# Which weight tiles are kept as bf16 in DRAM, and when they are stored

## The diff under test

48 tiles are kept instead of 63: 16 of them (FIRST) are stored behind their first fetch, in stage A, so that stages B, C and D read the copy, and 32 behind the second, as before. All 22 gate/up tiles and all 12 down tiles of layer 1 are kept, as before save that half of the former are stored a stage earlier; of layer 0 four gate/up tiles instead of eleven and no down tile. The feed-forward groups are two of 11 instead of 8, 8 and 6, with 12 activation buffers instead of 10 (the room comes from smaller constants, and a scan is cut into pieces of 256 columns for it). Stream 1 may hold 7 weight buffers instead of 5. The first weight tile of q waits for one block of x instead of three, and three constant loads wait for an earlier weight tile. Three constants of the scheduler's cost model change, so the order of all instructions may. The diff, without the smaller masks:

```diff
-DMA_BW = 330e3
+DMA_BW = 310e3
...
             if name != "transpose" and lt.shape[-1] == 32 and n >= 128:
-                n *= 0.5
+                n *= 0.25
...
-                d0, w = max(t + iss + 1.0, ring[e]), o.nbytes / DMA_BW
+                d0, w = max(t + (3.5 if e == "pool" else 2.0), ring[e]), o.nbytes / DMA_BW
...
-KG = (8, 8, 6)
+KG = (11, 11)
...
-                for k in range(2):
+                for k in range((n + 3) // 4):
                     m = min(4, n - 4 * k)
                     tm("d%d_%d%d%d" % (l, kg, half, k), w_down[l], np.arange(half * 512, half * 512 + 512), base + 4 * k, m)
...
-KEEP = (["o0%d%d" % (h, k) for h in range(2) for k in range(2)] + ["%s%d" % (x, p) for x in ("f", "qc", "vc", "gc") for p in range(2)] + ["gu0_%d" % j for j in range(0, 22, 2)]
-        + ["gu1_%d" % j for j in range(22)] + ["d%d_%d%d%d" % (l, kg, h, k) for l in range(2) for kg in range(3) for h in range(1 + l) for k in range(2)])
+FIRST = ["%s0" % x for x in ("f", "qc", "vc", "gc")] + ["o10%d" % k for k in range(2)] + ["gu1_%d" % j for j in range(1, 21, 2)]
+KEEP = FIRST + (["o0%d%d" % (h, k) for h in range(2) for k in range(2)] + ["gu0_%d" % j for j in range(2, 22, 5)]
+        + ["gu1_%d" % j for j in range(0, 22, 2)] + ["gu1_21"] + ["d1_%d%d%d" % (kg, h, k) for kg in range(2) for h in range(2) for k in range(3)])
...
-        pW = mkpool("wt", 10, 2048, BF16, dma=True, fifo=True, margin=0.4, caps={0: 7, 1: 5})
+        pW = mkpool("wt", 10, 2048, BF16, dma=True, fifo=True, margin=0.4, caps={0: 7, 1: 7})
...
-        pA = mkpool("af", 10, WM, BF16)
+        pA = mkpool("af", 12, WM, BF16)
...
-            if seen[name] == 2 and name in KEEP:
+            if seen[name] == (1 if name in FIRST else 2) and name in KEEP:
                 kept[name] = k = Buf("kept " + name)
...
(tables tb)  -.deps.add(early["g0"].writer)   +.deps.add(early["u1"].writer)
(wsT)        -.deps.add(early["u1"].writer)   +.deps.add(early["u0"].writer)
...
-            S.op("dve", lambda e: e.tensor_tensor_scan(out=th.ap[:, 0:nt], data0=rst[:, 0:nt], data1=th.ap[:, 0:nt], initial=0.0, op0=ALU.mult, op1=ALU.add), r=[r_id], w=[th])
+            def scan(e):
+                for lo in range(0, nt, 256):
+                    n = min(256, nt - lo)
+                    r = e.tensor_tensor_scan(out=th.ap[:, lo:lo + n], data0=rst[:, 0:n], data1=th.ap[:, lo:lo + n], initial=0.0, op0=ALU.mult, op1=ALU.add)
+                return r
+            S.op("dve", scan, r=[r_id], w=[th])
...
-        early["q0"].writer.deps.add(X[2].writer)
+        early["q0"].writer.deps.add(X[0].writer)
```

More of the change, by code:

```diff
@@ L569, in build_program @@
         pV = mkpool("vt", 6, 130, BF16)
-        pS = mkpool("st", 20, 16, F32)
+        pS = mkpool("st", 18, 10, F32)
         pM = mkpool("sm", 4, 64, F32)
@@ L578, in build_program @@
         identF = sb("identF", [16, 16], F32)
-        maskT = sb("maskT", [128, 128], F32)
-        rst = sb("rst", [128, 640], BF16)
+        maskT = sb("maskT", [128, 128], BF16)
+        rst = sb("rst", [128, 256], BF16)
         qz0 = sb("qz", [128, 16, 32], F32)
@@ L671, in setup @@
                 x = pX.get("tb%d" % kb)
-                S.op("sp", lambda e, x=x, kb=kb: e.dma_start(out=x.ap, in_=tb_d[kb]), w=[x], dma=x, nbytes=1 << 19, prio=-2.25).deps.add(early["g0"].writer)
+                S.op("sp", lambda e, x=x, kb=kb: e.dma_start(out=x.ap, in_=tb_d[kb]), w=[x], dma=x, nbytes=1 << 19, prio=-2.25).deps.add(early["u1"].writer)
                 S.op("act", lambda e, x=x, kb=kb: e.activation(out=Tb[kb][:].rearrange("p h q -> p (h q)"), in_=x.ap, func=AF.Exp), r=[x], w=[r_tab])
             x1 = pX.get("ws")
-            S.op("sp", lambda e: e.dma_start(out=x1.ap, in_=wsT_d.rearrange("p g t -> p (g t)")), w=[x1], dma=x1, nbytes=1 << 19, prio=-2.3).deps.add(early["u1"].writer)
+            S.op("sp", lambda e: e.dma_start(out=x1.ap, in_=wsT_d.rearrange("p g t -> p (g t)")), w=[x1], dma=x1, nbytes=1 << 19, prio=-2.3).deps.add(early["u0"].writer)
             S.op("pool", lambda e: e.affine_select(out=x1.ap.rearrange("p (g t) -> p g t", g=8), in_=x1.ap.rearrange("p (g t) -> p g t", g=8), compare_op=ALU.is_ge, fill=0.0, base=0,
@@ L681, in setup @@
             S.op("dve", lambda e: e.memset(rst[:], 1.0), w=[r_id])
-            S.op("dve", lambda e: e.memset(rst[:].rearrange("p (b n) -> p b n", b=5)[:, :, 0:1], 0.0), w=[r_id])
+            S.op("dve", lambda e: e.memset(rst[:, 0:129:128], 0.0), w=[r_id])
             S.op("pool", lambda e: e.memset(qz0[:], 0.0), w=[r_qz])
@@ L1079, in ffn @@
                         S.op("dve", lambda e, b=b, wd=wd, xs=xs: e.scalar_tensor_tensor(out=xs(), in0=b.ap[:, 0:wd], scalar=0.5, in1=xs(), op0=ALU.mult, op1=ALU.add), r=[b], w=[x])
-                        if layer == 1 and kg == 2 and half == 1:
+                        if layer == 1 and kg == 1 and half == 1:
                             dst = ys_d if blk == SB else y_d[(blk - 2) * 128:(blk - 1) * 128, :]
@@ L1248, in head_scan @@
                 S.op("dve", lambda e, m=m, sq=sq, s=s, o3=o3: e.tensor_reduce(out=s.ap[:, 0:m], in_=o3(sq), axis=AX.X, op=ALU.add), r=[sq], w=[s])
-                rsq(s, 0, 8, m, 128)
-                S.op("dve", lambda e, b=b, m=m, y1=y1, s=s, o3=o3: e.tensor_tensor(out=o3(y1), in0=c3(b, m), in1=s.ap[:, 8:8 + m].unsqueeze(2).broadcast_to([128, m, 128]), op=ALU.mult), r=[b, s], w=[y1])
+                rsq(s, 0, 4, m, 128)
+                S.op("dve", lambda e, b=b, m=m, y1=y1, s=s, o3=o3: e.tensor_tensor(out=o3(y1), in0=c3(b, m), in1=s.ap[:, 4:4 + m].unsqueeze(2).broadcast_to([128, m, 128]), op=ALU.mult), r=[b, s], w=[y1])
                 S.op("dve", lambda e, m=m, y1=y1, y2=y2, i0=i0, o3=o3: e.scalar_tensor_tensor(out=o3(y2), in0=g5()[:, i0:i0 + m, hs], scalar=1.0, in1=o3(y1), op0=ALU.add, op1=ALU.mult), r=[gt, y1], w=[y2])
```

## The program it belongs to

```python
# layer 0
q, k, v, zu, zv = split(rms(x) @ w_in_ab)                    # 1792 columns
x += concat([window_attention(q, k, v), chunk_gmlp(zu, zv)]) @ w_out_ab
x += (silu(rms(x) @ w_gate[0]) * (rms(x) @ w_up[0])) @ w_down[0]
# layer 1
q, f, i, g = split(rms(x) @ w_in_c)                          # 4 x 1024 columns
x += (rms_head(hgrn2_scan(q, f, i)) * sigmoid(g)) @ w_out_c
x += (silu(rms(x) @ w_gate[1]) * (rms(x) @ w_up[1])) @ w_down[1]
```

## The kernel as it stood

| what | before |
|---|---|
| median time of 3 runs | 1727.37 us |
| the profiled execution, its own time | 1732.16 us |
| its span, on the slowest core | 1730.6 us |
| TensorE matmul busy | 1618.1 us (93%) |
| VectorE / ScalarE / GpSimd busy | 1040.7 / 599.8 / 424.9 us |
| chain that ended last: TensorE / DMA | 81% / 11% |
| fetches of float32 tiles / of bf16 tiles / stores | 270 / 126 / 63 |
| share of the 16 DMA engines: q0 (GpSimd's) / q1 (SyncE's) / q10 (ScalarE's) | 61.8 / 9.1 / 2.7% |
| bytes of q1 | 55.35 MB |
| residual additions behind w_down (VectorE, L1079) | 210 of 665 ns in the mean |
| HBM read / written | 367.55 / 52.20 MB |

### Profiler output for the unedited kernel

The page is one execution under the profiler, slowest core; times in us unless marked ns, Lnnn a source line. Parts: engine busy times, 40 slices in busy tenths (PEclk is TensorE's granted clock), DMA queues, the critical chain, the costliest instruction groups (busy, mean ns, idle before and its releaser), DMA issues.

```text
span 1730.6 us, 35125 instructions; the slowest of 8 cores (1700.1 to 1730.6 us)
## 1 busy us (share of the span) xinstructions
PE 1618.1 (93%) x11767; PEld 984.0 (57%) x11767; DVE 1040.7 (60%) x2217; ACT 599.8 (35%) x1149; POOL 424.9 (25%) x747
## 2 busy tenths in 40 slices
PE   5799999999988999879998899989999989999998
PEld 3354445766556774555655666655554557756443
DVE  5575746766557775535645555577786567565443
ACT  3653314544136552233312413244341344332110
POOL 4352222211222222331312312221222221212110
PEclk9899999999999999989999999999999999999999
DMA  9679888989997796999998755657787645633642
GB/s 183 153 116 186 146 135 149 179 151 192 187 178 159 127 160 114 162 194 246 203 188 177 220 133 142 147 143 193 160 216 193 171 111 126 151 100 113 231 147 85
DMA packets 78815, 279.97 MB, mean 162 GB/s; under 512 B 8896, under 2 KB 10592, under 8 KB 78608
## 3 DMA queue, kind: packets, MB, share of 16 engines
q0 software_dynamic: 56928, 204.50, 61.8%
q1 hardware_dynamic: 15280, 55.35, 9.1%
q10 hardware_dynamic: 6432, 17.88, 2.7%
HBM read 367.55 MB, written 52.20 MB: 243 GB/s over the span
## 4 chain that ended last, share of the span: by engine, by line
PE 81%; DMA 11%; issue 3%; DVE 3%; ACT 1%; POOL 1%; ACTq 0%; DVEq 0%; SPq 0%; POOLq 0%
PE bank L1053 33%; PE bank L1073 19%; PE bank L778 9%; PE bank L1113 7%; DMA wt<-wall 5%; PE bank L1190 3%; PE bank L1144 3%; DMA wsc<-wt 1%; PE bank L769 1%; DMA sts<-X 1%; DMA X<-tb 1%; PE bank L992 1%; PE bank L927 1%; DMA nks<-p 1%; DMA wt<-cvt 1%
## 5 line engine op out<-in xcount | busy, mean ns | idle before, releaser
L1053 PE MATMUL bank<-hT,wt 128*128 128x264 bf16 (+3 forms) x4224 | 681.0, 317 | 10.1 <-DVE hT L772 4.9
L1053 PEld LDWEIGHTS bank<-hT,wt 128*128 128x128 bf16 x4224 | 410.4, 99 | 233.6 <-issue 19.7
L1073 PE MATMUL bank<-wt,af 128*128 128x512 bf16 x1452 | 338.1, 389 | 14.3 <-DMA wt<-wall 9.5
L646 POOL DMA_DIRECT2D wt<-wall x270 | 152.6, 566 | 613.9 <-PE bank L1053 174.9
L1057 ACT ACTIVATE ft<-bank 128x320 f32<-128x320 f32 (+3 forms) x264 | 122.6, 466 | 441.9 <-PE bank L1053 426.6
L1058 DVE SCALAR_TENSOR_TENSOR ft<-ft,bank 128x320 f32<-128x320 f32 (+3 forms) x264 | 137.0, 521 | 212.0 <-ACT ft L1057 211.1
L1073 PEld LDWEIGHTS bank<-wt,af 128*128 128x128 bf16 x1452 | 141.8, 100 | 185.4 <-issue 33.3
L1079 DVE SCALAR_TENSOR_TENSOR X<-bank,X 128x512 f32<-128x512 f32 (+1 forms) x210 | 138.9, 665 | 135.5 <-PE bank L1073 133.5
L1059 DVE TENSOR_TENSOR af<-ft,bank 128x320 bf16<-128x320 f32 (+3 forms) x264 | 137.3, 521 | 53.5 <-PE bank L1053 35.6
L644 POOL DMA_DIRECT2D wt<-wsc x126 | 69.0, 549 | 290.0 <-PE bank L1053 93.2
L659 POOL TENSOR_TENSOR st<-st,mhalf 128x1 f32<-128x1 f32 (+6 forms) x153 | 130.2, 852 | 20.7 <-POOL st L658 1.1
(11 more groups left out here) (205 smaller groups left out, 1628.9 us busy)
## 6 DMA issues: line engine op xcount, KB each, us to landing
wt<-wall POOLq DMA_DIRECT2D x260, 512.0 KB, 8.8
wt<-wsc POOLq DMA_DIRECT2D x120, 512.0 KB, 5.1
wsc<-wt SPq DMA_DIRECT2D x60, 512.0 KB, 9.2
X<-xin SPq DMA_DIRECT2D x18, 512.0 KB, 11.4
y<-X ACTq DMA_DIRECT2D x16, 512.0 KB, 9.5
X<-sin SPq DMA_DIRECT2D x16, 512.0 KB, 8.0
sts<-X ACTq DMA_DIRECT2D x16, 512.0 KB, 6.5
wt<-wall POOLq DMA_DIRECT2D x10, 256.0 KB, 12.1
```

Source lines behind the costliest of these rows:

```text
L646: S.op("pool", lambda e: e.dma_start(out=b.ap[:, 0:cols], in_=wall[g][:, 0:cols]), w=[b], dma=b, nbytes=512 * cols, lead=lead, prio=prio)
L1053: i = e.matmul(b.ap[:, 0:n], lhsT=w.ap[:, o + k * 128:o + k * 128 + 128], rhs=hT[st.par][:, k, lo:lo + n], start=(k == 0), stop=(k == 7))
L1073: i = e.matmul(b.ap[0:n], lhsT=act[k].ap[:, st.sl(blk)], rhs=w[k // 4].ap[:, (k % 4) * 512:(k % 4) * 512 + 512], start=(k == 0), stop=(k = ...
```

## A guess before measuring

TensorE was taken to bound the kernel nearly everywhere. 10 us of idle time back, 4 at the front and 1 from evictions, less 3 charged for float32, gave 12 us off: 1715 us, range 1692 to 1738.

## On the chip

The kernel now needs 1.2% less time.

The changed kernel takes 1708.93 us in the median against 1726.8 us before; the ratio is 0.9883, with a 95% interval of 0.9847 to 0.9919. One run at 1809.75 us, in which four cores ran at a clock of 0.91, is in this median but not in the ratio, by which the change is worth some 20 us and not the 18 us between the medians. The profiled execution took 1703.07 us, its span 1701.2 us.

A forecast was written before the change was run, and what follows sets the result against it.

The forecast's parts named there:

- TensorE's idle time is what moves: Whole kernel: TensorE's matmuls are busy 1618 of 1731 us, their number unchanged; only its 113 us of idle time can move.
- The place: From 700 to 940 us, the second stage's last feed-forward layer: 10 of about 21 us of TensorE idle time come back.
- lighter transfers: From 700 to 940 us: about 28 us of transfer fewer, taking the DMA share from 0.95 to some 0.83.
- GpSimd's queue behind a store: From 700 to 940 us: TensorE's chain meets a store landing in 19.8 us; the next fetch and norm wait behind it.
- Float32 in the second half: After 940 us: thirty fetches turn from bf16 to float32, about 39 us more transfer at lower DMA share; 3 us charged.
- The start: First 100 us, holding 33 us of TensorE idle time: starting weights and tables earlier gives 4 us.
- Fewer evictions: Feed-forward groups: two of 11 save 70 of 210 evictions, 47 us of VectorE, busy 60% of the time: 1 us.
- The rival: Second half: fewer spare buffers and the recast order make fetches late, ending at 1740 us; chance of slower 0.30.

## Review

### Why the prediction was right in time and wrong in cause

The forecast was 1715 us with 1692 to 1738; 1708.93 us was measured against 1726.8 us, a ratio of 0.9883. 12 us off were forecast; 18 were found by the medians and some 20 by the ratio.

- **The main cause of the gain: the order of the instructions, which the scheduler in the program makes from the kept tiles, the groups of 11 and the later landing times together.** With the three constants of its cost model alone put back, the same tiles, groups and transfers took 1747.25 us, 1.0082 of before instead of 0.9883. It is bandwidth and latency of transfers that count: with only these put back the kernel took 1744.59 us (1.0081). But the new constants alone, in the kernel before, cost 12 us (1.0069). All new but the kept tiles was 0.9942 of before, all new but the groups 0.9957. Undone one by one the three parts give back 10, 13 and 34 us, nearly three times the 20 us gained, each time with another order, so no part has a price of its own. In the step that gained most, the feed-forward step of layer 1 of the second stage, the mean idle time of TensorE was 15.0 us with everything old, 20.9 with the new constants alone, 15.8 with all new but the kept tiles, 8.3 with all new but the groups, 15.1 with all new but the constants, and 3.1 with all. A second order, made by moving the bandwidth constant by 0.6%, kept the gain (0.9816). The forecast treated the constants only as a risk.
- **TensorE's idle time is what moves: right for about half.** TensorE was called the bound nearly everywhere, with its matmuls untouched. In the mean of six cores the span fell by 22 us; 12 of them are idle time, which fell from 105.1 to 93.2 us. The other 10 are busy time of the same matmuls, which the forecast had taken as fixed: 1618.1 to 1604.6 us on the slowest core, where the down projections alone went from 338.1 to 323.7 us. With the groups of 8, 8 and 6 put back these took 330.8 us. The mean granted clock of the slowest core rose from 0.973 to 0.978, so part of it is less time at the lower level; how much the groups bring and how much the clock was not told apart.
- **The place: right.** Ten us of idle time were to come back in the feed-forward step of layer 1 of the second stage. There it fell from 15.0 to 3.1 us.
- **The reason given for it, lighter transfers: rightly sized, but not what decides.** 28 us of transfer were to leave a stretch of 240 us and lower the DMA share from 0.95 to 0.83. Some 31 us did leave the step (216 to 185 us on the slowest core); the share fell from 0.94 to 0.90 only, because the step became shorter as well. With the scheduler's old constants, though, the step had as little transfer (188 us, share 0.82) and idled 16.9 us on that core. With the changed order held and the sixteen early copies read as float32 again in the second stage, the share was 0.94, the mean idle time 5.9 us and the kernel as fast as the change (0.9867 of before). With the order of before held and the ten moved stores cut to a sixteenth, the share was 0.88, the idle time fell from 15.0 to 10.1 us and the time was 0.9982 of before, not told from 1. So lighter transfers without the order do not bring the gain. How much they add when fetches and stores are taken together in one order stays open.
- **GpSimd's queue behind a store: little of it went.** A store of 19.8 us on the chain was to be relieved, with the fetch and the norm that wait behind it. From 700 to 950 us GpSimd waited 14.6 us for stores before and 9.7 us after, in the whole span 14.6 and 18.0 us.
- **The landing times as such.** Worked out from the code, a float32 fetch of 1,048,576 bytes on an idle queue landed in the old cost model after 0.55 + 1.0 + 3.2 + 1.2 = 5.9 us and in the new one after 3.5 + 3.4 + 1.2 = 8.1 us; the median in the trace before is 8.8 us. The Trainium skill, "DMA: Bandwidth & Descriptors", section "Anatomy of one DMA — SWDGE (gpsimd) path", gives a transfer that GpSimd issues a nearly constant part of about 2 us besides its bytes; the trace agrees as far as it goes, since the shortest landing of a weight fetch before the change was 3.4 us, of a bf16 tile of 512 KB. But a truer cost model is not enough: with the old tiles and groups it cost 12 us.
- **Float32 in the second half: the term that was sized too small.** 3 us were charged, because the DMA share there is low. Nineteen tiles are no longer kept and four others are, which makes the net thirty fetches of the forecast. With the order held and the 38 fetches of the nineteen made bf16, the kernel was 0.9804 of before, about 14 us faster than the change (9 us in the profiled executions). Scaled to thirty fetches, an estimate of what the charge should have been is 11 us, or 7 by the profiles. The transfer itself was sized better: 1.3 us of all 16 engines more for a float32 tile than for a bf16 one were forecast, and by the share of GpSimd's queue on one core (64.7% of 1701.2 us, 61.5% of 1682.9 us with the 38 made bf16) an estimate is 1.7. In the feed-forward step of layer 0 of the fourth stage the idle time, up from 14.2 to 23.8 us, fell to 18.5 us.
- **The start: too hopeful.** 4 us were forecast from earlier weights and tables; idle time up to the end of the first feed-forward step fell from 32.8 to 31.1 us.
- **Fewer evictions: not priced.** VectorE's 46 us (138.9 to 93.3) were given 1 us. With groups of 8, 8 and 6 put back, 13 us went, but in another order, so what the evictions are of it is not shown. In the last feed-forward step, which has no other work beside it, it was 2.6 us (126.3 instead of 123.7 us on one core).
- **The rival.** Late fetches in the second half were the way to 1740 us. Float32 did hurt there, but the other steps gained more. An order can take the kernel past 1740 us: with the old constants it ended at 1747.25 us, but its mean idle time of 19.5 and 15.1 us in the feed-forward steps of layer 1 of the first two stages, 8.3 and 3.1 with the new ones, lies in the first half.
- **Luck in the sum.** That 12 us came near is in part luck: 10 us of matmul time and 5.6 us of idle time in the feed-forward step of layer 0 of the second stage were not forecast, and they made up for the fourth stage, where the idle time grew by 9.6 us.

Open: by which moves the new order spares the waits. Three of the parts were undone one at a time, one was added alone, and the weight buffers of stream 1 (7 instead of 5) and the earlier start were not tried by themselves.

### What to carry to other kernels

When a program schedules itself, a change of its data and a change of its cost model are one change: undoing a part computes another order, and the loss is not that part's price. Hold the order and alter only the transfers to price a transfer; recompute to price a choice. And do not read a stretch's DMA share as the cause of its waits: here the same step idled 3 us at 0.90 and 17 us at 0.82. A share can also hide what left: 31 us of transfer went and the share fell by 0.04, because the step shrank with them.

### What the runs showed that was not expected

- The three constants of the scheduler's cost model were worth 34 us in the changed kernel and cost 12 us in the one before, the same three numbers.
- Fetches still cost where the DMA engines are far from full: with 38 fetches of the second half halved, the DMA share of the feed-forward step of layer 0 of the fourth stage was 0.68 instead of 0.76 on one core, the kernel some 14 us faster, and TensorE waited 6.9 instead of 10.8 us there for the samples' states.
- The cores drew together: where all of them had a clock near 0.98, their spans lay within 18 to 37 us in the kernel before and within 9 to 25 us in four executions of the changed one. What does it is not shown.
- Where the idle time of the feed-forward step of layer 1 of the second stage went, its mean granted clock rose from 0.96 to 1.00 of full speed on the slowest core, so that hardly any of it ran at the lower level, 1.2 GHz, any more. In the feed-forward step of layer 0 of the fourth stage, where idle time grew, it fell from 0.97 to 0.93.
